# Decoder step on eight cores: norm and forget weights in x's first chunk, squares added on GpSimd

**Profile.** The page is one execution under the profiler, slowest core; times in us unless marked ns, Lnnn a source line. Parts: engine busy times, 40 slices in busy tenths (PEclk is TensorE's granted clock), DMA queues, the critical chain, the costliest instruction groups (busy, mean ns, idle before and its releaser), DMA issues.

```text
span 234.0 us, 3715 instructions; the slowest of 8 cores (229.8 to 234.0 us)
## 1 busy us (share of the span) xinstructions
PE 219.4 (94%) x1388; PEld 167.5 (72%) x1388; DVE 168.0 (72%) x298; ACT 129.6 (55%) x195; POOL 49.0 (21%) x68
## 2 busy tenths in 40 slices
PE   7599999969999999989999999998899999999993
PEld 5479949925898699769969978975566365555673
DVE  1498995997933933653665978757997459999895
ACT  3698359606623724571345249528489159697361
POOL 2034267014660004823910000000000003000000
PEclk9999999997999999999999999999997999999999
DMA  4989979938996792799999999995856899992001
GB/s 81 286 236 258 293 237 267 274 74 206 292 337 188 211 266 92 221 310 215 169 198 209 303 324 343 350 346 149 273 167 176 257 306 269 281 339 45 3 0 46
DMA packets 17846, 52.06 MB, mean 222 GB/s; under 512 B 4905, under 2 KB 5165, under 8 KB 17684
## 3 DMA queue, kind: packets, MB, share of 16 engines
q1 hardware_dynamic: 14836, 43.12, 62.4%
q0 software_dynamic: 2704, 8.67, 14.9%
q10 hardware_dynamic: 288, 0.04, 0.1%
HBM read 50.82 MB, written 3.35 MB: 231 GB/s over the span
## 4 chain that ended last, share of the span: by engine, by line
PE 61%; DVE 19%; ACT 4%; issue 4%; DVEq 0%; ACTq 0%
PE pj L669 47%; DVE w_lo L1231 9%; PE tr L1030 2%; ACT w_hi L1049 2%; PE tr L922 2%; PE sc L880 2%; PE tr L857 1%; PE tr L869 1%; DVE probT L1386 1%; PE tr L903 1%; ACT merged L1105 1%; PE sc L893 1%; DVE prob L1379 1%; PE pj L693 1%; DVE merged L1611 1%
## 5 line engine op out<-in xcount | busy, mean ns | idle before, releaser
L1231 DVE TENSOR_TENSOR w_lo<-w_raw,w_hi 128x1024 fp32r<-128x1024 f32 x75 | 92.7, 1262 | 24.2 <-ACT w_hi L1049 23.7
L1049 ACT ACTIVATE w_hi<-w_raw 128x1024 fp32r<-128x1024 f32 x75 | 76.7, 1051 | 29.7 <-PE pj L669 20.3
L669 PE MATMUL pj<-h_hi,w_hi 128*128 128x258 f32 (+2 forms) x224 | 64.9, 290 | 1.2 <-DVE w_lo L1261 1.2
L669 PE MATMUL pj<-h_hi,w_lo 128*128 128x258 f32 (+2 forms) x224 | 63.1, 282 | 0.0
L669 PE MATMUL pj<-h_lo,w_hi 128*128 128x258 f32 (+2 forms) x224 | 62.9, 281 | 0.0
L669 PEld LDWEIGHTS pj<-h_hi,w_hi 128*128 128x128 f32 x224 | 42.4, 189 | 2.6 <-DVE w_lo L1261 1.5
L669 PEld LDWEIGHTS pj<-h_lo,w_hi 128*128 128x128 f32 x224 | 42.6, 190 | 0.5 <-issue 0.5
L669 PEld LDWEIGHTS pj<-h_hi,w_lo 128*128 128x128 f32 x224 | 42.5, 190 | 0.0
L669 PE MATMUL pj<-w_hi,h_hi 128*66 128x512 f32 x72 | 29.4, 409 | 0.4 <-DVE w_lo L1231 0.4
L669 PE MATMUL pj<-w_lo,h_hi 128*66 128x512 f32 x72 | 29.0, 403 | 0.0
L669 PE MATMUL pj<-w_hi,h_lo 128*66 128x512 f32 x72 | 28.9, 401 | 0.0
(11 more groups left out here) (306 smaller groups left out, 322.0 us busy)
## 6 DMA issues: line engine op xcount, KB each, us to landing
w_raw<-in_w SPq DMA_DIRECT2D x75, 512.0 KB, 7.4
xT<-in_xT SPq DMA_DIRECT2D x8, 257.0 KB, 7.9
out_buf<-in_buf POOLq DMA_DIRECT2D x6, 256.0 KB, 7.3
curve<-curve_dram POOLq DMA_DIRECT2D x6, 128.0 KB, 7.0
out_buf<-in_buf POOLq DMA_DIRECT2D x3, 254.0 KB, 7.2
toep<-gen_dram POOLq DMA_DIRECT2D x4, 176.0 KB, 13.6
w_raw<-in_w SPq DMA_DIRECT2D x2, 256.0 KB, 6.5
kv_buf<-in_buf POOLq DMA_DIRECT2D x2, 256.0 KB, 6.0
```

Source lines behind the costliest of these rows:

```text
L669: ins = mm(out, lhs[a], rhs[b], start=first and i == 0, stop=last and i == 2)
L1049: af(hi_of(n)[:, :], raw(n)[:, :], ACT.Copy).then_inc(S["hi"], 1)
L1231: V.tensor_tensor(lo_of(n)[:, :], raw(n)[:, :], hi_of(n)[:, :].bitcast(F32), ALU.subtract).then_inc(S["lo_v"], 1)
```

**Timings so far.**

| what | value |
|---|---|
| median of three runs | 236.42 us (235.6, 236.42, 249.14) |
| profiled execution, slowest core (core 3) | span 234.0 us; the cores 229.8 to 234.0 us |
| PE busy | 219.4 us (94%) |
| DVE busy | 168.0 us (72%) |
| ACT busy | 129.6 us (55%) |
| POOL busy | 49.0 us (21%) |
| granted TensorE clock of core 3 | 0.984 of full speed |
| DMA | 52.06 MB, mean 222 GB/s |

**Reference program.**

```python
h = rmsnorm(x, g_pre)
qa, ka, va, fa, za, qb, kb, vb, zb, ga, gb = jnp.split(h @ w_in, cuts, axis=-1)
logf = log_sigmoid(fa + b_f)
o_a, o_b, state = attend(qa, ka, va, logf, qb, kb, vb)
u_a = (o_a * silu(za)) @ w_br_a
u_b = (o_b * silu(zb)) @ w_br_b
merged = sigmoid(ga) * u_a + sigmoid(gb) * u_b
x = x + rmsnorm(merged @ w_out, g_post)
x = x + sigmoid(x @ w_ple_gate) * rmsnorm(p_i @ w_ple, g_ple)
```

**Change tried.** Four things are done together. (1) g_pre and the forget weights are put in front of x's first chunk in DRAM and come with it in one load, `head`, of 72 more columns; ScalarE's two loads go away, and the other chunks lie one after the other in DRAM. (2) The second chunk is loaded ahead of the first half of weight tile 0, and that half is split after the second chunk on ScalarE and VectorE. (3) The forget products of a chunk are made ahead of the key products of the chunk before it. (4) GpSimd adds the squares, three additions ahead of four small loads that it issues, and four behind them.

```diff
+HEAD = DC + DC * AH
-            for c in range(DC):
-                sp.dma_start(xT[:, c, :], A["xT"][:, c, :]).then_inc(s_x[c], 16)
+            sp.dma_start(head[:, 0:HEAD + NT], A["head"]).then_inc(s_x[0], 16)
+            for c in range(1, DC):
+                sp.dma_start(xT[:, c, :], A["xT"][c - 1]).then_inc(s_x[c], 16)
...
-                if c == 0:
+                if c == 1:
                     sp.dma_start(raw(0)[:, 0:HALF], A["w"][0][:, 0:HALF]).then_inc(S["w0a"], 16)
...
+            def add_squares(c):
+                pool.wait_ge(S["sq"], c + 1)
+                if c > 1:
+                    pool.wait_ge(S["acc"], c - 1)
+                G.tensor_tensor(sq_sum[:, :], sq_sum[:, :], sq[c % 2][:, :], ALU.add).then_inc(S["acc"], 1)
+
+            for c in range(1, DC // 2):
+                add_squares(c)
             pool.wait_ge(S["hi"], 1)
             pool.dma_start(pt_i[:, :], A["pages"].to_broadcast([P, PAGES])).then_inc(S["pt"], 16)
             pool.dma_start(relb[0:32, :], A["rel_bias"]).then_inc(S["small"], 16)
             pool.dma_start(bf[:, :], A["b_f"]).then_inc(S["small"], 16)
             pool.dma_start(self_bias[:, :], A["rel_self"]).then_inc(S["small"], 16)
+            for c in range(DC // 2, DC):
+                add_squares(c)
+            pool.wait_ge(S["acc"], DC - 1)
...
+                forget_products(0)
+                blank_products(2)
+                for c in range(1, DC):
+                    forget_products(c)
+                    key_products(c - 1)
+                key_products(DC - 1)
...
-            act.dma_start(g_pre[:, :], A["g_pre"]).then_inc(S["g"], 16)
-            act.dma_start(wf_raw[:, :, :], A["wf"]).then_inc(S["wf"], 16)
...
                 if c == 0:
-                    act.wait_ge(S["wf"], 16)
                     af(wf[:, :, :, :], wf_raw[:, :, :].unsqueeze(2).to_broadcast([P, DC, 5, AH]), ACT.Copy).then_inc(S["wfh"], 1)
+                if c == 1:
                     act.wait_ge(S["w0a"], 16)
                     af(hi_of(0)[:, 0:HALF], raw(0)[:, 0:HALF], ACT.Copy).then_inc(S["hi0a"], 1)
...
+                if c == 1:
                     dve.wait_ge(S["hi0a"], 1)
                     V.tensor_tensor(lo_of(0)[:, 0:HALF], raw(0)[:, 0:HALF], hi_of(0)[:, 0:HALF].bitcast(F32), ALU.subtract).then_inc(S["lo0a"], 1)
...
-                if c > 0:
-                    dve.wait_ge(S["sq"], c + 1)
-                    if c > 1:
-                        dve.wait_ge(S["acc"], c - 1)
-                    V.tensor_tensor(sq_sum[:, :], sq_sum[:, :], sq[c % 2][:, :], ALU.add).then_inc(S["acc"], 1)
```

More of the change, by code:

```diff
@@ L271, in build @@
         sel = lambda p, n: const[0:n, C_SEL + p * P:C_SEL + (p + 1) * P]
-        g_pre = sb("g_pre", [P, DC])
         rs_bc = sb("rs_bc", [P, NT])
@@ L329, in build @@
         bf = sb("bf", [AH, 1])
-        wf_raw = sb("wf_raw", [P, DC, AH])
         ms, rs, rt = sb("ms", [P, KB + 1]), sb("rs", [P, KB + 1]), sb("rt", [P, KB + 1])
@@ L347, in build @@
         start = cursor[0]
-        xT = sb("xT", [P, DC, NT])
+        head = sb("head", [P, HEAD + DC * NT])
+        g_pre, wf_raw = head[:, 0:DC], head[:, DC:HEAD].rearrange("p (c h) -> p c h", h=AH)
+        xT = head[:, HEAD:HEAD + DC * NT].rearrange("p (c t) -> p c t", t=NT)
         sq = [sb(f"sq{i}", [P, NT]) for i in range(2)]
@@ L396, in build @@
         gen_dram = nc.dram_tensor("gen_dram", [BH, PITCH], F32).ap()
-        names = ("const small core table xo g idx pt wf gather lf bufs gend toep gpost "
+        names = ("const small core table xo idx pt gather lf bufs gend toep gpost "
                  "sq acc ms root rsbc hh hl wfh wfl relb zero idxr genc "
@@ L742, in first_projections, with forget_products @@
                 banks = [open_job(j) for j in jobs]
-                for c in range(DC):
+                def forget_products(c):
                     pe.wait_ge(S["hl"], c + 1)
[L745 to L757, removed]
+                    for b, (lo, hi) in zip(banks[:2], HALVES):
+                        both = wf[:, c, :, :].rearrange("p a b -> p (a b)")
+                        if c:
+                            mm(b[0:AH, 0:hi - lo], wf[:, c, 0, :], h_lo[:, c, lo:hi], start=False, stop=False)
+                        ins = mm(b[0:5 * AH, 0:hi - lo], both, h_hi[:, c, lo:hi], start=c == 0, stop=c == DC - 1)
+                        if c == 0:
+                            mm(b[0:AH, 0:hi - lo], wf[:, c, 0, :], h_lo[:, c, lo:hi], start=False, stop=False)
@@ L758, in first_projections, with key_products @@
                         if c == DC - 1:
                             ins.then_inc(S["job"], 1)
-                    if c == 0:
-                        blank_products(2)
+                def key_products(c):
+                    if c in (0, DC // 2):
+                        pe.wait_ge(*((S["lo0a"], 1) if c == 0 else lo_done[0]))
+                    for b, (lo, hi) in zip(banks[2:], HALVES):
+                        ins = product(b[:, 0:hi - lo], stationary(0, c), (h_hi[:, c, lo:hi], h_lo[:, c, lo:hi]), c == 0, c == DC - 1)
+                        if c == DC - 1:
+                            ins.then_inc(S["job"], 1)
@@ L1053, in _ @@
             af(st_a[:, 3:4], st_a[:, 3:4], ACT.Square)
-            act.wait_ge(S["g"], 16)
             for c in range(DC):
@@ L1252, in _ @@
             V.memset(st_a[:, :], 0.0).then_inc(S["warm"], 1)
-            dve.wait_ge(S["g"], 16)
             for c in range(DC):
@@ L1656 @@
         "w": weight_tiles(w_in, x["w_br_a"][0], x["w_br_b"][0], x["w_out"][0], x["w_ple"][0], x["w_ple_gate"][0]),
-        "wf": np.ascontiguousarray(w_in[:, COL_F:COL_F + AH].reshape(DC, P, AH).transpose(1, 0, 2)),
-        "g_pre": np.ascontiguousarray(x["g_pre"][0].reshape(DC, P).T),
         "g_post": np.ascontiguousarray(x["g_post"]),
@@ L1667 @@
     }
+    same_head = np.concatenate([x["g_pre"][0].reshape(DC, P).T, w_in[:, COL_F:COL_F + AH].reshape(DC, P, AH).transpose(1, 0, 2).reshape(P, DC * AH)], axis=1)
     maps = []
@@ L1674 @@
         mask, hot, wrap = core_constants(c)
-        maps.append({**same, "xT": chan(rows), "xo": np.ascontiguousarray(rows[:OWN]), "pT": chan(np.concatenate([ps, ps, x["p_prompt"][0, 0][tokens[:MINE]]])),
+        maps.append({**same, "head": np.concatenate([same_head, chan(rows)[:, 0]], axis=1), "xT": np.ascontiguousarray(chan(rows)[:, 1:].transpose(1, 0, 2)), "xo": np.ascontiguousarray(rows[:OWN]), "pT": chan(np.concatenate([ps, ps, x["p_prompt"][0, 0][tokens[:MINE]]])),
                      "mask": mask, "tables": hot, "wrap": wrap, "pages": np.ascontiguousarray(x["page_table"][c:c + 1]),
```

**Forecast.** The prediction took the mean squares, waiting for GpSimd's last addition, to move the kernel's end nearly one for one. It added 2.8 us for the additions to 236.4 us, giving 239.2 us, range 236.2 to 242.0.

**Effect.** New time over old: 1.0219, so slower.

The changed kernel took 242.49 and 242.73 us, where the kernel before took 235.6, 236.42 and 237.95 us: a ratio of 1.0219 on record, with a 95% interval of 1.0141 to 1.0298, some 5.2 us on 236.42. (The plain means of these runs, 242.6 and 236.7 us, lie 6.0 us apart.) Two more executions of the changed kernel took 253 and 254 us with one die at a lower clock, as one of 249 us of the kernel before did, and the comparison leaves such slow runs out. The prediction had 239.2 us and a range up to 242.0.

A forecast was written before the change was run, and what follows sets the result against it.

The forecast's parts named there:

- what bounds the stage: First 20 us: mean squares start at 20.41 us; what moves them moves the kernel's end nearly one for one.
- the chain through the two square buffers and the small loads: GpSimd's four load issues, 2.25 us, precede the fourth addition; with two square buffers, ScalarE's square 6 waits for that addition.
- the price of the additions: Seven 128x512 additions on GpSimd before the mean squares: 1.4 to 1.5 us each, costing 2.8 us.
- The sum: GpSimd from 10.8 us on: three additions, the load issues, four additions; 2.8 us later at 1.4 to 1.5 us each.
- lower bound: GpSimd additions at 1.3 us each: the last ends at 22.3 us, 2 us after the 20.41 of before.
- The upper of the two prices: GpSimd additions at 1.79 us each: the last ends at 25.6 us, 5 us late.
- VectorE's 0.69 us per chunk: VectorE's work on each chunk that the change removes; little of what is removed was said to count.
- the loads: Start of kernel: second chunk and first half weight tile only change places; the later still lands near 9.44 us.
- The early forget weights: Forget chunk 0 starts some 1.5 us earlier; the removals are worth about 0.3 us at the key products' end.
- the table load: GpSimd's table load, with its bias table cast, comes some 5 us later, still landing ahead of use.
- The way to the other side: GpSimd adds in under 1 us, the sum is ready with the key products, early forget products give 1 us: 235.4 us.

**Why the prediction was wrong.**

The changed kernel took 242.49 and 242.73 us, 2.19% more than the kernel before (1.41% to 2.98%), some 5.2 us. The prediction had the direction and the path right, and sized the loss at 2.8 us, with a range that ended at 242.0 us, just under the measured times. The step that failed is the size of GpSimd's chain of additions, which was to put the mean squares 2.8 us later and put them 4.5 us later in the median of the cores (19.9 to 24.4 us); beside it, two terms stood at nothing, VectorE held up by GpSimd and TensorE's clock behind the wait (1.2 us).

**The main cause is the move of the seven additions of squares to GpSimd.** With the additions alone moved and all else as before, the ratio was 1.0348 (1.0258 to 1.0437); with all of the change but that, it was 1.0048 (0.9974 to 1.0122). In the first case the mean squares started at 25.0 us in the median of the cores, in the second at 19.8, as before (19.9).

**Held: what bounds the stage.** It was said that the mean squares wait for the last addition, and that their delay goes to the end nearly one for one. TensorE waited 0.66 to 1.30 us for the last addition on seven of the eight cores; on core 2 the key products ended later than the additions. On core 7 the mean squares came 5.7 us later (20.23 to 25.97 us), and that core's span grew by 7.3 us (233.4 to 240.7), 1.2 us of it through the clock, below.

**Held: the chain through the two square buffers and the small loads.** The loads stood between the third and the fourth addition for 2.2 us, as said, and ScalarE waited 2.81 us for the fourth addition before it could square chunk 6. But that wait alone was not the loss: with a buffer for each square the last chunk was split at 15.1 to 18.3 us, and the mean squares still started at 23.7 us in the median.

**Failed: the price of the additions, the largest term.** The sum took 1.4 to 1.5 us for each, between 1.29 and 1.79 us of other additions in the kernel before, for 2.8 us in all. It went from 10.8 us over three additions, the loads and four additions to about 23.2 us. (Its lower bound, 22.3 us with 1.3 us each, is 22.2 when added up; that changes nothing.) In the changed kernel an addition took 1.61 us in the mean on core 7. The last four followed each other at 1.81 us (7.25 us, where the sum had 5.8). The first three ended at 16.4 us, where the sum had 15.2, though the first had started at 9.5: GpSimd waited 2.03 and 0.48 us for the squares of the third and the fourth chunk, which the sum had left out. So the last ended at 25.9 us on this core. The upper of the two prices, 1.79 us, which gave 5 us, was near the mark for the last four; an addition of the changed kernel took 1.28 us with VectorE idle and up to 2.2 us beside it, and a VectorE that splits chunks was part of the case.

**Missed: GpSimd holds VectorE up.** The prediction priced only those who wait for GpSimd, and booked VectorE's 0.69 us per chunk as freed. In the changed kernel the split of a chunk on VectorE went from 0.75 to 1.06 us in the mean, so eight of them took 8.3 us instead of 6.0, and half of what the additions had freed (4.8 us) was gone. The test is the kernel before with seven additions on GpSimd that nobody waits for and that share no data: the ratio was 1.0345 (1.0148 to 1.0542), VectorE's additions went from 0.69 to 1.77 us and its splits from 0.75 to 1.77 where GpSimd was adding, and back to 0.68 and 0.74 while it issued loads. (In the changed kernel one split on each core took 1.77 to 1.82 us while GpSimd only issued loads; no run here shows why.) Bringing the small loads ahead of the additions shows the same from the other side: the additions ended near 21 us, but four splits beside them took 6.86 us, and the mean squares came only 0.9 us earlier. The Trainium skill, on the page "SBUF — State Buffer", section "SBUF: two separate sides", has VectorE and GpSimd share a pair of ports as an exclusive lock for a whole instruction, taken by a VectorE operation of two SBUF inputs against a GpSimd operation that reads SBUF. The trace agrees that one stands still for the other: 1.77 us is the 0.68 us of the operation and 1.09 us of standing still. That is less than the 1.28 us that one GpSimd addition takes with VectorE idle, so a hold for the whole length of the recorded addition is not what it shows.

**Missed: TensorE's clock.** The prediction had no term for it. It was at full level up to 48 us in the kernel before. In the changed kernel TensorE waited 1.30 us for the last addition on core 7, had been busy 1.70 us of the 3 us from 24 us on, and then had a granted clock of 0.57 from 27 to 30 us. The work from the mean squares to the eviction of the roots took 7.68 us instead of 6.49, on seven of the eight cores; on the one whose TensorE was still at work when the last addition ended (core 2, 22.74 against 23.56 us) it took 6.50. That is 1.2 us. A wait doesn't always bring it: with the additions alone moved, one core of eight waited 1.05 us for the last addition, kept its full clock and took 6.6 us for the same work.

**Failed, and small: the loads.** It was said that the second chunk and the first half weight tile only change places, and that the later of the two still lands near 9.44 us. The half tile was there by 8.2 us, but the third chunk came late on three of the eight cores: its split started 1.0 to 1.6 us later than before on cores 1, 5 and 7 (on core 7 at 11.46 us instead of 10.42), at the same time on core 0, and 0.8 to 1.4 us earlier on the other four (on core 6 at 8.53). The three late cores are the three with the latest mean squares, 25.5 to 26.0 us against 23.2 to 24.8 on the other five. TensorE's clock fell on six of the eight cores between 12 and 18 us. With the additions back on VectorE this was left on two cores of eight, one of them 3 us late at the mean squares; over the timed runs it made no difference that can be told from zero. The early forget weights did come (their split at 4.97 us instead of 6.23 on core 7) and bought next to nothing, where 0.3 us had been said: on the six undisturbed cores the mean squares were at 19.4 to 19.8 us, and at 19.2 to 20.4 on the same cores before.

**Held: the table load.** It was issued at 28.22 us instead of 23.51 on core 7 and landed 4.1 us later, and the first bias product started at 41.70 us; TensorE did not wait for it.

**The way to the other side** was a GpSimd that adds in under 1 us. Its fastest addition on core 7 took 1.28 us, with VectorE idle. The Trainium skill, on the page "GPSIMD Engine Reference", section "8. Key points", has VectorE about twice as fast at elementwise work; here it is 0.69 against 1.28 us, 1.9 times.

**What to carry to other kernels.**

Work moved from VectorE to GpSimd is not off VectorE: while both ran instructions with two operands in SBUF, each held the other up, and 0.7 us of VectorE became 1.77. Price the move by GpSimd's time per instruction beside a busy VectorE (1.6 to 1.8 us here, for 0.69), add the stillstand of VectorE's next instruction, and ask who waits for the last result. Where TensorE ends up waiting for it, add what the clock may cost behind the wait, 1.2 us here on the seven cores that had waited 0.7 to 1.3 us.

**What was not expected of the hardware.**

- A VectorE instruction on 128x514 f32 with two SBUF operands took 0.68 to 0.75 us alone and mostly 1.7 to 1.8 next to a GpSimd addition. In the kernel with the seven spare additions there was little between; in the changed kernel 10 of the 34 that were held up on the eight cores took 0.9 to 1.3 us. Seven GpSimd additions that nobody waited for made the mean squares 8.3 us late (28.2 instead of 19.9 us), more than the seven that others did wait for (25.0), since VectorE then had its own additions beside them, and these were held up as well.
- VectorE holds GpSimd up in turn, and not for one instruction only. In the kernel before, a cast of 33x12 on GpSimd took 1.90 us on core 3 and ended at 20.95 us, just after VectorE's row of three two-operand instructions (18.42 to 20.91 us):

```profile
19.05 1.90 POOL L548 CAST relb_r<-relb 33x12 fp32r<-33x12 f32 x1
```

```profile
19.09 0.69 DVE L1269 TENSOR_TENSOR sq_sum<-sq_sum,sq 128x514 f32<-128x514 f32 x1
19.69 1.22 DVE L1231 TENSOR_TENSOR w_lo<-w_raw,w_hi 128x1024 fp32r<-128x1024 f32 x1
```

The cast ended 0.05 us after the last of VectorE's back-to-back instructions on seven of the eight cores, and took 1.1 to 2.3 us there. On core 4 it fell between two VectorE instructions and took 0.19 us, as it did on the seven cores of the changed kernel where no two-operand instruction of VectorE ran beside it.
